# Another order of all engines around the first shift, the norm weights of v spread by TensorE, w_s in 4 KB rows, and POOL as the multiplier of v in the first three tiles

## The edit

The tensor, scalar, vector, POOL and SP programs get another order between the scale's landing and the convolution of tile 0: TensorE opens v of tiles 0 and 1 earlier and both halves of tile 2 before the bias row of v, and closes all six halves behind it; ScalarE takes v of both halves, then u, and the evictions of C of tile 0 between tiles 0 and 1. gvB no longer comes by a broadcasting DMA but from four matmuls of the constants. w_s is loaded as 4 KB rows instead of 512 B rows, turned by TensorE, and its triangle is cut on wmT instead of on the loaded tile. In tiles 0 to 2 POOL does the multiplication by gvB. X of tiles 2, 3 and 4 is loaded later in SP's order, and the 2-row constants of b_s are made earlier on DVE.

```diff
@@ -180,7 +180,7 @@
...
     vn, vn_off = many("vn", 2, DA, BF16)
-    xn = [[at("xn%d%d" % (i, j), (vn_off, wout_off)[i] + 4096 * j, D, F32) for j in range(2)] for i in range(2)]
+    xn = [[at("xn%d%d" % (i, j), (vn_off, wout_off + 8192)[i] + 4096 * j, D, F32) for j in range(2)] for i in range(2)]
     uT, _ = many("uT", 2, 4 * TILE, BF16)
...
@@ -235,10 +235,10 @@
...
     st88 = sqv[0:88, 0:128]
-    wst = at("wst", bT_off, 1024, F32).rearrange("p (h s) -> p h s", h=8)
+    wst = at("wst", bT_off, 1024, F32).rearrange("p (r s) -> p r s", r=8)
     col = at("col", aT_off, 512, F32)
-    cols = [col, at("col2", bT_off, 512, F32)]
-    col4 = [t.rearrange("p (c t) -> p c t", c=4) for t in cols]
+    col4 = {q: t.rearrange("p (c t) -> p c t", c=4) for q, t in
+            (("gv", col), (2, col), (3, tmpx[1]), (4, col), (5, at("col5", bT_off, 512, F32)))}
     hst = sw[4][:, 0:8]
...
@@ -265,6 +265,9 @@
...
     def vg_of(i, j):
         return vgs[2 + j if i == 1 else j]
+
+    def vn_flag(i):
+        return vnp_done if i < 3 else vn_done
...
@@ -397,7 +401,7 @@
...
             for c in range(4):
-                ins = eng.matmul(ps[:, c * 128:(c + 1) * 128], lhsT=col4[q == 5][:, c, :], rhs=identf, start=True, stop=True)
+                ins = eng.matmul(ps[:, c * 128:(c + 1) * 128], lhsT=col4[q][:, c, :], rhs=identf, start=True, stop=True)
             ins.then_inc(*ps_col.up(q))
...
@@ -545,8 +549,8 @@
...
             eng.matmul(ps, lhsT=indK[0:34, :], rhs=bsK[0:34, :], start=True, stop=False, skip_group_check=True)
-            pe.wait_ge(wmT_done, 1)
-            pe.wait_ge(vn_done, (i, j))
+            pe.wait_ge(made, "tril")
+            pe.wait_ge(vn_flag(i), (i, j))
             for h in range(8):
...
@@ -573,9 +577,9 @@
...
                 pe.wait_ge(*before)
-                pe.wait_ge(made, "tril")
-                for hh in range(4):
-                    ins = eng.transpose(ps[:, hh * 128:(hh + 1) * 128], wst[:, half * 4 + hh, :], identf)
+                pe.wait_ge(wst_in, 0)
+                for r in range(4):
+                    ins = eng.transpose(ps[:, r * 128:(r + 1) * 128], wst[:, half * 4 + r, :], identf)
                 ins.then_inc(*ps_set.up(("wst", half)))
...
@@ -760,39 +764,37 @@
...
         banks.ring, banks.i = [0, 1], 0
+        spread_cols("gv")
         ada_cols(2)
...
         first_transposes(0, 1)
+        ada_cols(3)
         first_transposes(1, 0)
-        ada_cols(3)
+        u_part(0, 1)
+        first_transposes(1, 1)
         u_part(1, 0)
-        first_transposes(1, 1)
-        u_part(0, 1)
         u_part(1, 1)
...
         spread_cols(3)
+        v_open(0, 0)
+        v_open(0, 1)
         a_transposes(2, 0)
         a_transposes(2, 1)
-        v_open(0, 0)
-        v_open(0, 1)
+        v_open(1, 0)
+        v_open(1, 1)
+        ada_cols(0)
         u_part(2, 0)
         u_part(2, 1)
-        v_open(1, 0)
-        v_open(1, 1)
         spatial_setup()
-        ada_cols(0)
+        v_open(2, 0)
         ada_cols(1)
+        v_open(2, 1)
+        bias_row_of_v()
         bias_cols("u")
-        bias_row_of_v()
-        v_close(0, 0)
-        v_close(0, 1)
-        v_close(1, 0)
-        v_close(1, 1)
-        v_open(2, 0)
-        v_close(2, 0)
-        v_open(2, 1)
-        v_close(2, 1)
+        for i in range(3):
+            v_close(i, 0)
+            v_close(i, 1)
         banks.ring, banks.i = [0, 1, 2, 5], 0
...
@@ -933,9 +935,9 @@
...
         def spread_rows(q):
-            dst = g1B if q < 4 else gt1B
+            dst = gvB if q == "gv" else (g1B if q < 4 else gt1B)[:, q % 2 * 512:q % 2 * 512 + 512]
             act.wait_ge(ps_col, q)
-            eng.activation(out=dst[:, q % 2 * 512:q % 2 * 512 + 512], in_=home["col", q], func=AF.Copy).then_inc(*g1_done.up(q))
+            eng.activation(out=dst, in_=home["col", q], func=AF.Copy).then_inc(*g1_done.up(q))
...
@@ -957,9 +959,8 @@
...
         def spatial_weights(half):
             act.wait_ge(ps_set, ("wst", half))
-            act.wait_ge(gvB_in, 0)
-            eng.activation(out=wmT[:, half * 4:half * 4 + 4, :], in_=home["wst", half].rearrange("p (h t) -> p h t", h=4),
-                           func=AF.Copy).then_inc(*wmT_done.up(half))
+            eng.activation(out=wmT.rearrange("p h (t r) -> p r (h t)", r=8)[:, half * 4:half * 4 + 4, :],
+                           in_=home["wst", half].rearrange("p (r t) -> p r t", r=4), func=AF.Copy).then_inc(*wmT_done.up(half))
...
@@ -982,7 +983,8 @@
         def v(i, j):
...
             if i > 1:
-                act.wait_ge(vn_done, (0 if i == 2 else i - 1, j))
+                before = 0 if i == 2 else i - 1
+                act.wait_ge(vn_flag(before), (before, j))
             eng.activation(out=vg_of(i, j), in_=home["v", i, j], func=AF.Gelu_apprx_tanh).then_inc(*vg_done.up((i, j)))
...
@@ -1057,6 +1059,7 @@
...
         scale_x(0, 1)
+        spread_rows("gv")
         first_h(0, 0)
...
@@ -1064,9 +1067,9 @@
...
         first_h(1, 0)
-        first_h(1, 1)
         for half in range(2):
             u_raw(0, half)
+        first_h(1, 1)
         for half in range(2):
...
@@ -1080,12 +1083,13 @@
...
         for i in range(3):
-            for j in range(2):
-                v(i, j)
-                u(i, 2 * j)
-                u(i, 2 * j + 1)
-        for c in range(4):
-            c_of(0, c)
+            v(i, 0)
+            v(i, 1)
+            for c in range(4):
+                u(i, c)
+            if i == 0:
+                for c in range(4):
+                    c_of(0, c)
         for c in range(4):
...
@@ -1206,11 +1210,15 @@
...
         def spread_cols(q):
-            hf = q % 2
-            dve.wait_ge(mod_done, q)
-            if q in (3, 4):
-                dve.wait_ge(ps_col, q - 1)
-            eng.tensor_copy(out=col4[q == 5], in_=modT[q // 2][:, hf * 4:hf * 4 + 4, 16:17].broadcast_to([128, 4, 128])).then_inc(*col_done.up(q))
+            if q == "gv":
+                dve.wait_ge(set_done, "cst")
+                src = cst[:, C_GV:C_GV + 4].unsqueeze(2)
+            else:
+                dve.wait_ge(mod_done, q)
+                src = modT[q // 2][:, q % 2 * 4:q % 2 * 4 + 4, 16:17]
+            if q in (2, 4):
+                dve.wait_ge(ps_col, {2: "gv", 4: 2}[q])
+            eng.tensor_copy(out=col4[q], in_=src.broadcast_to([128, 4, 128])).then_inc(*col_done.up(q))
...
@@ -1245,10 +1253,10 @@
...
             tt(v3, v3, rs.unsqueeze(2).broadcast_to([128, 8, 64]), ALU.mult).then_inc(*vn_done.up(("x", i, j)))
+            if i < 3:
+                return
             dve.wait_ge(vn_done, ("x", i, j))
-            dve.wait_ge(gvB_in, 0)
-            if i:
-                dve.wait_ge(ps_sp, (i - 1, j))
+            dve.wait_ge(ps_sp, (i - 1, j))
             tt(vn[j], vg_of(i, j), gvB, ALU.mult).then_inc(*vn_done.up((i, j)))
...
@@ -1527,26 +1535,11 @@
...
         eng.tensor_copy(out=cst, in_=home["cst"][:, 0:88]).then_inc(*set_done.up("cst"))
+        spread_cols("gv")
         row_mean("A", 0, 0)
...
         first_h(0, 0)
-        row_mean("A", 1, 0)
-        row_mean("A", 1, 1)
-        eng.memset(blk, 0.0).then_inc(*set_done.up("blk0"))
-        dve.wait_ge(set_done, "blk0")
-        eng.memset(blk[0:64, 0:1], 1.0).then_inc(*set_done.up("blk1"))
-        eng.memset(blk[64:128, 1:2], 1.0).then_inc(*set_done.up("blk"))
-        ada_cols(3)
-        first_h(0, 1)
-        first_h(1, 0)
-        first_h(1, 1)
-        spread_cols(2)
-        spread_cols(3)
-        row_mean("A", 2, 0)
-        row_mean("A", 2, 1)
-        a_normed(2, 0)
-        a_normed(2, 1)
         dve.wait_ge(made, "ind2")
...
@@ -1559,22 +1552,38 @@
...
         eng.tensor_copy(out=bslo[0:2, :], in_=bstmp[0:2, :]).then_inc(*set_done.up("bslo"))
-        dve.wait_ge(ps_set, "scw")
-        eng.tensor_copy(out=scw, in_=home["scw"][:, 0:8]).then_inc(*set_done.up("scw"))
+        row_mean("A", 1, 0)
+        row_mean("A", 1, 1)
+        ada_cols(3)
+        first_h(0, 1)
+        spread_cols(2)
+        spread_cols(3)
+        first_h(1, 0)
+        first_h(1, 1)
+        eng.memset(blk, 0.0).then_inc(*set_done.up("blk0"))
+        dve.wait_ge(set_done, "blk0")
+        eng.memset(blk[0:64, 0:1], 1.0).then_inc(*set_done.up("blk1"))
+        eng.memset(blk[64:128, 1:2], 1.0).then_inc(*set_done.up("blk"))
+        row_mean("A", 2, 0)
+        row_mean("A", 2, 1)
+        a_normed(2, 0)
+        a_normed(2, 1)
         ada_cols(0)
...
         shift(shT, slice(0, 4), (32, 0), 32)
+        dve.wait_ge(ps_set, "scw")
+        eng.tensor_copy(out=scw, in_=home["scw"][:, 0:8]).then_inc(*set_done.up("scw"))
         ada_cols(1)
...
         shift(shT, slice(4, 8), (32, 1), 32)
+        bias_row_of_v()
         bias_cols("u")
-        bias_row_of_v()
         v_mean(0, 0)
         v_mean(0, 1)
+        bias_cols("C")
         v_normed(0, 0)
         v_normed(0, 1)
-        bias_cols("C")
         v_mean(1, 0)
...
@@ -1797,6 +1806,13 @@
...
+        def v_scaled(i, j):
```

(40 more changed lines are left out.)

## The computation

```python
def chunk_spatial_mix(v, w_s, b_s):          # chunks of 128 rows, 8 heads of 64
    wm = jnp.tril(w_s)
    return jnp.einsum('hts,bnshd->bnthd', wm, vc) + jnp.transpose(b_s)[None, None, :, :, None]

def layer(x, c, conv_prev, ...):
    mod = jax.nn.silu(c) @ w_ada + b_ada
    sh1, sc1, gt1, sh2, sc2, gt2 = jnp.split(mod, 6)
    h = rmsnorm(x, g_mix) * (1.0 + sc1) + sh1
    u, v, bg, cg, hin = jnp.split(h @ w_in, 5)                 # 512 columns each
    u = jax.nn.gelu(u)
    v = rmsnorm(jax.nn.gelu(v) by heads of 64, g_v)
    a_out = u * chunk_spatial_mix(v, w_s, b_s)
    b_out = bg * short_conv(cg * hin)                          # 3 taps
    x = x + gt1 * (concat(a_out, b_out) @ w_out)
    h2 = rmsnorm(x, g_ffn) * (1.0 + sc2) + sh2
    x = x + gt2 * (jnp.square(jax.nn.relu(h2 @ w_ff1)) @ w_ff2)
    return x                                                   # then a final rmsnorm
```

## Baseline

| what | value |
|---|---|
| time, median of 3 runs (lowest to highest) | 780.17 us (778.71 to 780.32) |
| the profiled execution's own time | 778.76 us |
| its span on the slowest core, and on all cores | 777.2 us, 772.9 to 777.2 us |
| busy: PE, DVE, ACT, POOL | 722.7, 371.9, 267.4, 143.4 us |
| chain that ended last: PE, DVE, DMA, issue, ACT | 86%, 4%, 3%, 3%, 2% |

### Its profile

One profiled execution on the slowest core, in us unless ns is written; L12 is line 12 of the kernel. 1 busy time (PEld: TensorE's weight loads), 2 busy tenths in 40 slices (PEclk: granted clock), 3 DMA queues, 4 the chain that ended last, 5 costly groups with the idle time before them and its releaser, 6 DMA issues.

```text
span 777.2 us, 15936 instructions; the slowest of 8 cores (772.9 to 777.2 us)
## 1 busy us (share of the span) xinstructions
PE 722.7 (93%) x5767; PEld 496.0 (64%) x5767; DVE 371.9 (48%) x804; ACT 267.4 (34%) x572; POOL 143.4 (18%) x155
## 2 busy tenths in 40 slices
PE   1568779999999998999999999999999999999996
PEld 0455358675757757774794684774874864865854
DVE  0131486766767666550644443444434543533523
ACT  3441613532424325350442251350440540531511
POOL 4230331346372632310010000000000000000000
PEclk9878779999999999999999999999999999999998
DMA  8999988796979927990121311302303301201001
GB/s 145 204 184 158 203 151 121 100 186 147 164 157 176 202 39 124 170 176 3 42 71 24 80 39 53 83 2 55 81 2 55 82 1 55 82 15 41 29 1 54
DMA packets 56049, 73.00 MB, mean 94 GB/s; under 512 B 14484, under 2 KB 43926, under 8 KB 55974
## 3 DMA queue, kind: packets, MB, share of 16 engines
q0 software_dynamic: 32320, 36.70, 33.8%
q1 hardware_dynamic: 23654, 35.30, 15.9%
HBM read 90.72 MB, written 14.86 MB: 136 GB/s over the span
## 4 chain that ended last, share of the span: by engine, by line
PE 86%; DVE 4%; DMA 3%; issue 3%; ACT 2%; DVEq 0%; POOL 0%; ACTq 0%; POOLq 0%; SPq 0%
PE ps L722 29%; PE ps L730 25%; PE ps L440 10%; PE ps L567 7%; PE ps L754 4%; DMA ada<-w_ada 2%; PE ps L491 2%; PE ps L471 2%; PE ps L459 1%; DMA X<-x_p 1%; PE ps L378 1%; DVE acc L1166 1%; PE ps L667 1%; DVE hb L1166 1%; PE ps L411 1%
## 5 line engine op out<-in xcount | busy, mean ns | idle before, releaser
L722 PE MATMUL ps<-hT,wff 128*128 128x256 bf16 (+1 forms) x2048 | 228.7, 273 | 3.0 <-DVE tmpy L1163 1.7
L722 PEld LDWEIGHTS ps<-hT,wff 128*128 128x128 bf16 x2048 | 199.8, 98 | 30.9 <-issue 3.8
L730 PE MATMUL ps<-wff,f1T 128*128 128x512 bf16 (+1 forms) x928 | 194.6, 372 | 0.0
L1788 POOL TENSOR_TENSOR stat<-stat,mhalf 128x1 f32<-128x1 f32 (+1 forms) x64 | 56.7, 888 | 557.8 <-DVE stat L1169 557.8
L1029 ACT ACTIVATE rr<-ps,bF 128x256 f32<-128x256 f32 x256 | 117.6, 472 | 110.3 <-PE ps L722 65.8
L730 PEld LDWEIGHTS ps<-wff,f1T 128*128 128x128 bf16 x928 | 90.8, 98 | 101.4
L1163 DVE TENSOR_TENSOR f1T<-rr 128x256 bf16<-128x256 f32 x256 | 106.8, 425 | 78.3 <-ACT rr L1029 77.2
L1163 DVE TENSOR_TENSOR tmpy<-ps,gt1B 128x512 f32<-128x512 f32 (+1 forms) x33 | 22.3, 675 | 129.6 <-PE ps L730 109.8
L1040 ACT ACTIVATE tmpA<-X 128x1024 f32<-128x1024 f32 x14 | 14.8, 1058 | 153.5 <-DVE X L1163 153.5
L1810 POOL TENSOR_TENSOR X<-tmpx,X 128x512 f32<-128x512 f32 x32 | 41.9, 1319 | 22.8 <-DVE tmpx L1163 22.8
L1166 DVE SCALAR_TENSOR_TENSOR hb<-X,stat,g1B 128x1024 bf16<-128x1024 f32 x28 | 38.3, 1383 | 1.6 <-POOL stat L1788 1.6
(11 more groups left out here) (199 smaller groups left out, 661.2 us busy)
## 6 DMA issues: line engine op xcount, KB each, us to landing
wff<-w_ff POOLq DMA_DIRECT2D x16, 1024.0 KB, 20.5
ada<-w_ada POOLq DMA_DIRECT2D x12, 1024.0 KB, 19.5
X<-x_p SPq DMA_DIRECT2D x16, 512.0 KB, 9.6
y_p<-X SPq DMA_DIRECT2D x14, 512.0 KB, 3.2
x_scr<-X SPq DMA_DIRECT2D x12, 512.0 KB, 7.1
X<-x_scr SPq DMA_DIRECT2D x12, 512.0 KB, 5.4
wout<-w_out POOLq DMA_DIRECT2D x2, 1024.0 KB, 14.5
win_u<-w_in POOLq DMA_DIRECT2D x2, 512.0 KB, 22.8
```

The source lines that it names most:

```text
L722: ins = eng.matmul(ps[:, 0:w], lhsT=wff1[p][:, k, o:o + 128], rhs=h[:, k, 0:w], start=(k == 0), stop=(k == 7))
L730: ins = eng.matmul(ps[:, 0:w], lhsT=f1T[:, k, rows(j)], rhs=wff2[:, k, lo:lo + w], start=(k == 0), stop=(k == 31))
L1788: return eng.tensor_tensor(out=out, in0=in_, in1=mhalf[:, 0:n], op=ALU.pow)
```

## Forecast, written ahead of the run

TensorE, with no idle slice behind the first 113 us, was taken as the bound: 6.2 - 2 from hb, 1.9 from Cs, about 4 from DVE, less 3 returning for bT, make 7 us off 780.2: 773.2 us, 768 to 779.

## Measured

Change in run time: -1.2%.

| | before | after |
|---|---|---|
| time, median (lowest to highest) | 779.44 us (777.54 to 780.32), 4 runs | 769.5 us (768.81 to 771.17), 4 runs |
| the profiled execution's own time | 778.76 us | 768.81 us |
| its span on the slowest core, and on all cores | 777.2 us, 772.9 to 777.2 us | 766.8 us, 761.7 to 766.8 us |
| mean granted clock of TensorE by core | 0.971 to 0.973 | 0.979 to 0.988 |
| busy: PE, DVE, ACT, POOL | 722.7, 371.9, 267.4, 143.4 us | 722.4, 369.9, 271.7, 151.6 us |

The changed kernel is faster: its time over that of the kernel before is 0.9879, with a 95% interval of 0.9853 to 0.9905. The medians differ by 9.9 us; 1.2% of 779.4 is 9.4 us. Now and then an execution of any of these kernels runs some per cent longer, with four of the cores at a lower clock throughout; the medians and ratios in this document are of the other executions.

What follows compares the result with a forecast made beforehand.

Steps and rivals of the forecast that it cites:

- the wait for the evicted C (Cs): TensorE's wait for Cs: C of tile 0 is evicted straight behind tile 0's v and u, so 1.9 us go.
- The wait for hb: Ahead of tile 2's transposes: v_open of tile 0 fills TensorE's 6.2 us wait, of which 4 us were counted as gained.
- such a late landing: At the wait for hb: win_v or the second shift piece may land late under loaded DMA, so 2 us were kept.
- DVE's relief: Ahead of the first gated product: most of DVE's 4.29 us idle goes and six 0.69 us multiplications leave; about 4 us.
- the way to a slower end that the forecast named: POOL and DVE slow each other: six multiplications at about 3 us put vn of tile 2 behind b; 783 us.
- what returns: Behind the closes, TensorE has less to do while ACT works through three tiles: 3 us return in the bT wait.

## Looking back

### Why the prediction was right about the time, and which terms of its sum were not

**The main cause.** TensorE went through the same 232 matmul instructions, from the spread of the scale's columns to the bias columns of C, in 30.0 us instead of 42.4 on the slowest core. Of these 12.5 us, 4.9 are idle time that is gone, and 7.6 are busy time: the granted clock in that stretch was 1.00 instead of 0.76, so it did not fall to the lower of its two levels, 1.2 of 2.4 GHz, as it had before. As a mean of the eight cores the stretch took 31.6 us instead of 42.0, with 4.2 us less idle and 6.3 less busy time, at a clock of 0.95 instead of 0.76. Another 3.6 us came ahead of the stretch, by the new order of the first transposes: with that order put back alone the stretch began 4.1 us later. Behind the stretch 2.5 us were lost, 1.8 of them as busy time at a lower clock. Another 0.3 us came by the first output projection, which starts 11.8 us earlier.

The page on TensorE in the Trainium skill ("TensorE: Matmul & The Clock Gate", section "What's actually happening") says that a monitor sets the array's clock by how busy it has lately been; the clocks of 1.00 and 0.76 in these stretches agree with it. That a wait brings the clock down, and that this costs time, is shown by putting v of tile 0 back behind the transposes in the changed kernel: as means of the cores PE was idle for 8.9 us in the stretch and busy for 27.8, at a clock of 0.86, and the time rose by 6.6 us. But the sum of the idle time doesn't decide it alone: with the front order put back, PE was idle for 5.7 us, no more than in the changed kernel, and the clock was 0.89.

**Direction and size.** The forecast was 773.2 us, 768 to 779, from a gain of 7 us. Measured were 769.5 us and a ratio of 0.9879 (0.9853 to 0.9905), so about 9.4 to 9.9 us. The forecast took the worth of the change to be the idle time of TensorE that it removes. The busy time saved by the clock, 6.3 us, and the earlier start, 3.6 us, had no term in its sum; its terms for the wait for the evicted C (Cs) and for DVE, 1.9 and about 4 us, brought little. So it was in part luck that the sum came as near as it did.

**The wait for hb.** These are the normed rows of tile 2, which TensorE has to transpose. The forecast let the wait fall from 6.2 to 2 us, by v of tile 0 ahead of the transposes. It fell to 2.2 us on the slowest core. On the seven others it was 0 to 1.5 us, but TensorE waited 0.6 to 3.5 us for the weights win_v, which now are needed earlier; the forecast had kept 2 us for such a late landing. What the sum left out was the clock behind the wait. With this one order taken back in the changed kernel the wait was 5.3 us, the clock of the stretch 0.86, and the kernel cost 6.6 us more.

**What the forecast took as independent was not.** It credited the fill of that wait as a term by itself. With only this order put into the kernel before, the time was 779.09 us, a ratio of 0.9990 (0.9975 to 1.0006). The wait shrank there too, to 3.1 us on the slowest core, but hb came no earlier, the next matmuls hung on the same transposes, and they ran at the lower clock, 5.87 us instead of 3.66. 3.4 us were won at the bias of C; 2.1 of them were gone by the first output projection, mostly as busy time at a lower clock, and the rest by the end. In the changed kernel the same order pays together with pieces that the sum gave no term to: the earlier front order, which brings the spread of the scale forward by about 4 us and hb with it (4.4 us of time when put back alone); the lighter loads of w_s and gvB, without which TensorE waits 3.5 to 5.0 us for the first piece of the shift on seven of eight cores (772.91 us); and v of tile 2 ahead of the closes, without which the clock falls to 0.62 on the slowest core in the wait for the shift (772.63 us). In the traces each of these, put back alone, delays the first output projection by 4.9 to 6.9 us, out of 11.8 that the whole change wins there. They don't add up; that each brings the work forward only as far as the next one allows is the likely reason. For the loads, v of tile 2 and ScalarE's order the intervals of the times overlap with that of the changed kernel, so their single worth in time is only bounded, at about 1.5 to 3.4 us each by ratios and medians. The mean of the eight cores' spans, which varies less, rose clear of its scatter with each of them put back: by 2.7 us for the loads, 4.2 for v of tile 2 and 4.1 for ScalarE's order, by 5.6 for v of tile 0 and 5.3 for the front order, all out of 10.6.

**DVE's relief.** This term failed. The forecast gave about 4 us to DVE, the earlier gated product and the six multiplications less. The first gated product did come 12 us earlier, but the closes of v alone came 9 us earlier, and ScalarE's evictions in their new order did the rest. With the multiplications back on DVE the kernel took 770.45 us, a ratio of 0.9880 against 0.9879, so on the slowest core no worth was measured, within about 3 us either way; as a mean of the cores the spans were 1.8 us longer, and part of such a difference stood in the trace ahead of the first of these operations. DVE gave up six operations of 0.69 us, but others beside POOL's work were stretched by 3.6 us in sum (0.69 to 1.68, for one). This is the way to a slower end that the forecast named, at a size that only cancels the relief: POOL's single multiplications took 1.26 us, and the last two 2.99 together, not 3 each. The page "SBUF — State Buffer" of the Trainium skill (section "SBUF: two separate sides") says that a VectorE operation with two SBUF inputs and a GpSimd operation that reads SBUF exclude each other for a whole instruction. The trace fits: the multiplication ran from 77.22 to 78.48 us, and DVE's operation, begun at 77.34, ended at 79.02, 0.54 behind it. It doesn't fit everywhere: the same DVE operation, begun at 75.72 beside POOL's power of 128x8 (75.60 to 77.24), took its usual 0.69 us.

**Cs and what returns.** The wait of 1.9 us for Cs did go. The forecast let 3 us return in the wait for bT, the product that ends the convolution of tile 0. That wait shrank to 4.1 us; a wait of 3.8 for the gated product took the place of that for Cs, since DVE's mean of tile 1 stands ahead of it and ScalarE reaches tile 1 only behind C of tile 0. The stretch behind the bias of C grew by 4.0 us on the slowest core and by 2.5 as a mean of the cores, 1.8 of them by the clock and 0.7 by idle time. So the size was right and the place wrong. With ScalarE's old order the wait for Cs was 8.5 us and the time 772.58 us.

**Not foreseen at all.** The copies of w_s to wmT, now written with a step of 8 elements, take 4.70 us for two instead of 1.1, and TensorE waits 2.6 us for them. With the old form of the loads that wait was 0.7.

**Open.** Whether the 4 KB rows, the missing broadcast of gvB or the triangle, which POOL cuts on wmT instead of on the loaded w_s, lets the shift land earlier was not tried apart. The later loads of X, the earlier issue of the load of win_h and the earlier constants of b_s were not taken back in any run. No run had two of the parts alone on the kernel before, so which pair is the least that pays isn't known. And the clock's share can't be had apart from the waits that bring it down; the 7.6 us are read from busy times of the same instructions. As a mean of the cores nothing of the 11.8 us is lost behind the first output projection: the profiled spans differ by 11.7. The slowest core of the changed kernel keeps 10.4 of its 12.2, mainly because from 280 to 300 us its clock was 0.91, while the seven others had 1.00 there; why isn't known.

### What to carry to other kernels

Ahead of a landing, price a wait of TensorE at more than its idle time: the matmuls behind it may run at 1.2 instead of 2.4 GHz, which here cost more (6.3 us as a mean of the cores) than the idle time itself (4.2). Look at the clock of the next stretch as well: 1.8 us went there again. When such waits follow each other, expect little from filling one of them, and ask of each fill what the next instruction hangs on. Before moving an elementwise product from VectorE to GpSimd, look at what VectorE does meanwhile and whether GpSimd's operation holds it up; here 3.6 of 4.1 us came back. And where the time is that of the slowest of several cores, compare the mean of all cores too: it told the small parts apart, which the time did not.

### What the runs showed of the hardware that was not expected

- ScalarE copied 128x512 fp32 from PSUM to contiguous bf16 in 0.59 us, and in 2.43 and 2.78 us when each bf16 element was written 16 bytes behind the last one. The page "SBUF — State Buffer" of the Trainium skill (section "Door 1: The DMA port swizzle") speaks of 16-byte lines and a penalty for accesses that go to a new one each time. The copies' times agree; a smaller step was not run.
- The same 32 matmuls of u of tile 2 took 3.65 us without a wait ahead of them and 6.31 us behind a wait of 4.63 us: that wait cost 2.7 us more than its own length. Not every wait does: behind the same two waits of 1.0 and 1.2 us, 16 matmuls of v took 3.62 us in the changed kernel's profile and 5.30 with the front order put back.
- The 512 KB of w_s landed in 10.4 us as rows of 4 KB (10.4 to 12.1 in the six kernels that load it so) and in 18.4 and 21.0 us as rows of 512 B, in two kernels in which the broadcast of gvB ran beside it, so the rows alone are not shown to be the cause.
